# First weights and splits of the merge made one stage earlier, out-projection weights loaded during the merge

### Which function is being tuned?

```python
def layer_tail(x, y_a, y_b, w_br_a, w_br_b, w_merge, w_out, ln1_g, ln1_b,
               peer_wq, peer_keys, peer_u, peer_v, ln2_g, ln2_b):
    B, T, D = x.shape
    gates = jax.nn.sigmoid(jnp.einsum('btd,de->bte', x, w_merge)).reshape(B, T, 2, D)
    merged = gates[:, :, 0] * (y_a @ w_br_a) + gates[:, :, 1] * (y_b @ w_br_b)
    h = layer_norm(DN_ALPHA * x + merged @ w_out, ln1_g, ln1_b)
    return layer_norm(DN_ALPHA * h + peer_ffn(h, peer_wq, peer_keys, peer_u, peer_v), ln2_g, ln2_b)
```

### What was edited?

A new function places the merge's buffers before the sample attention. That stage now loads the weights of tiles 0 and 1 of both branches as it begins, casts the activations of branch 0 and their residuals in portions of four chunks behind groups 0 and 1 (residuals behind groups 1 and 2), and splits the weights of tile 0 behind groups 2 and 3. The merge splits only the activations of branch 1, and its first tile runs both token halves of branch 0 before those of branch 1. The out-projection weights get four buffers of their own, loaded by the merge behind the gate loads of tiles 3 and 5; the norm stage no longer loads them.

```diff
+def place_merge(s):
+
+    at = s.at
+    s.mw_raw = at("m_raw", 43296, [P, 2, 2, DC, P])
+    s.mw_lo = at("m_lo", 43296, [P, 2, 2, DC, P], F32R)
+    s.mw_hi = [at("m_hi0", 40064, [P, 2, DC, P], F32R), at("m_hi1", 14336, [P, 2, DC, P], F32R)]
+    s.y_raw = [s.yaT, s.ybT]
+    s.y_lo = [at("m_yalo", 5632, [P, DC, T], F32R), at("m_yblo", 25728, [P, DC, T], F32R)]
+    s.y_hi = [at("m_yahi", 1280, [P, DC, T], F32R), at("m_ybhi", 18688, [P, DC, T], F32R)]
+    s.mT = at("mT", 32640, [P, DC, T])
+    s.wo = [[at("wo0a", 47392, [P, 4, 512]), at("wo0b", 49440, [P, 4, 512])],
+            [at("wo1a", 30080, [P, 4, 512]), at("wo1b", 36992, [P, 4, 512])]]
+
...
+    place_merge(s)
...
+        @block.sync
+        def _(sp):
+            for q in range(2):
+                for m in range(2):
+                    sp.dma_start(s.mw_raw[:, q, m, :, :].rearrange("p c n -> p (c n)"), io.branch_tiles[q, m])\
+                      .then_inc(s.mw_in[q][m], 16)
 
...
+            def y_low(q):
+                for dc in range(4 * q, 4 * q + 4):
+                    dve.wait_ge(yh_done, dc + 1)
+                    dve.tensor_tensor(s.y_lo[0][:, dc, :], s.y_raw[0][:, dc, :], s.y_hi[0][:, dc, :].bitcast(F32), ALU.subtract)
...
                 turned(j)
+                if j < 3:
+                    y_low(j - 1)
+            for m in range(2):
+                dve.wait_ge(wh_done, m + 1)
+                dve.tensor_tensor(s.mw_lo[:, 0, m, :, :], s.mw_raw[:, 0, m, :, :], s.mw_hi[0][:, m, :, :].bitcast(F32), ALU.subtract)
             rows_out(3)
...
                 if j + 2 < 4:
                     exponentials(j + 2)
+                    for dc in range(4 * j, 4 * j + 4):
+                        act.copy(s.y_hi[0][:, dc, :], s.y_raw[0][:, dc, :]).then_inc(yh_done, 1)
+                if j == 2:
+                    for m in range(2):
+                        act.wait_ge(s.mw_in[0][m], 16)
+                        act.copy(s.mw_hi[0][:, m, :, :], s.mw_raw[:, 0, m, :, :]).then_inc(wh_done, 1)
...
-    w_raw = at("m_raw", 9984, [P, 2, 2, DC, P])
-    w_lo = at("m_lo", 9984, [P, 2, 2, DC, P], F32R)
-    w_hi = at("m_hi", 14336, [P, 2, 2, DC, P], F32R)
-    s.mT = mT = at("mT", 36992, [P, DC, T])
-    sg = at("m_gate", 41344, [P, 2, 2, T])
-    pr = at("m_prod", 43520, [P, 2, 2, HALF])
-    y_raw, y_lo = [s.yaT, s.ybT], [at("m_yalo", 5632, [P, DC, T], F32R), at("m_yblo", 25728, [P, DC, T], F32R)]
-    y_hi = [at("m_yahi", 32640, [P, DC, T], F32R), at("m_ybhi", 1280, [P, DC, T], F32R)]
-    s.wo = at("wo", 43520, [P, DC, D])
+    w_raw, w_lo, w_hi, mT = s.mw_raw, s.mw_lo, s.mw_hi, s.mT
+    sg = at("m_gate", 9984, [P, 2, 2, T])
+    pr = at("m_prod", 12160, [P, 2, 2, HALF])
+    y_lo, y_hi = s.y_lo, s.y_hi
...
         def _(sp):
             for q in range(DC):
-                for m in range(2):
-                    if q >= 2 and m == 0:
-
-                        sp.wait_ge(m_psum, 2 * (q - 1))
-                    sp.dma_start(w_raw[:, q % 2, m, :, :].rearrange("p c n -> p (c n)"), io.branch_tiles[q, m])\
-                      .then_inc(w_in[q % 2][m], 16)
                 if q >= 2:
-
+                    sp.wait_ge(m_psum, 2 * (q - 1))
+                    for m in range(2):
+                        sp.dma_start(w_raw[:, q % 2, m, :, :].rearrange("p c n -> p (c n)"), io.branch_tiles[q, m])\
+                          .then_inc(w_in[q % 2][m], 16)
                     sp.wait_ge(p_done, 2 * (q - 1))
                 for g in range(2):
                     sp.dma_start(sg[:, q % 2, g, :], io.gate_pre[g * DC + q]).then_inc(g_in[q % 2], 16)
+                if q in (3, 5):
+                    for c in range(2):
+                        src = io.w_out[512 * c:512 * (c + 1), 512 * (q // 5):512 * (q // 5 + 1)].rearrange("(c p) n -> p c n", p=P)
+                        sp.dma_start(s.wo[q // 5][c][:, :, :], src).then_inc(s.wo_in[q // 5], 16)
 
         @block.tensor
         def _(pe):
-            for u in range(2 * DC):
+            def product(u, m):
                 q, half = u // 2, u % 2
                 toks = slice(half * HALF, (half + 1) * HALF)
+                if half == 0 and q:
+                    pe.wait_ge(wl_done, 2 * q + m - 1)
+                out = ps[:, 2 * (u % 4) + m, 0:HALF]
+                for dc in range(DC):
+                    if u == 0 and m == 1:
+                        pe.wait_ge(yl_done, dc + 1)
+                    pe.matmul(out, w_hi[q % 2][:, m, dc, :], y_hi[m][:, dc, toks], start=(dc == 0), stop=False)
+                    pe.matmul(out, w_hi[q % 2][:, m, dc, :], y_lo[m][:, dc, toks], start=False, stop=False)
+                    last = pe.matmul(out, w_lo[:, q % 2, m, dc, :], y_hi[m][:, dc, toks], start=False,
+                                     stop=(dc == DC - 1))
+                if m == 1:
+                    last.then_inc(m_psum, 1)
+
+            for u, m in ((0, 0), (1, 0), (0, 1), (1, 1)):
+                product(u, m)
+            for u in range(2, 2 * DC):
                 if u >= 4:
 
                     pe.wait_ge(p_done, u - 3)
                 for m in range(2):
-                    if half == 0:
-                        pe.wait_ge(wl_done, 2 * q + m + 1)
-                    out = ps[:, 2 * (u % 4) + m, 0:HALF]
-                    for dc in range(DC):
-                        if u == 0:
-                            pe.wait_ge(yl_done, DC * m + dc + 1)
-                        pe.matmul(out, w_hi[:, q % 2, m, dc, :], y_hi[m][:, dc, toks], start=(dc == 0), stop=False)
-                        pe.matmul(out, w_hi[:, q % 2, m, dc, :], y_lo[m][:, dc, toks], start=False, stop=False)
-                        last = pe.matmul(out, w_lo[:, q % 2, m, dc, :], y_hi[m][:, dc, toks], start=False,
-                                         stop=(dc == DC - 1))
-                last.then_inc(m_psum, 1)
+                    product(u, m)
...
-            y_high(0)
-            high(0, 0)
-            high(0, 1)
-            y_high(1)
+                act.copy(w_hi[q % 2][:, m, :, :], w_raw[:, q % 2, m, :, :]).then_inc(wh_done, 1)
+
+            for dc in range(DC):
+                act.copy(y_hi[1][:, dc, :], s.y_raw[1][:, dc, :]).then_inc(yh_done, 1)
...
-            def y_low(m):
-                for dc in range(DC):
-                    dve.wait_ge(yh_done, DC * m + dc + 1)
-                    dve.tensor_tensor(y_lo[m][:, dc, :], y_raw[m][:, dc, :], y_hi[m][:, dc, :].bitcast(F32), ALU.subtract)\
-                       .then_inc(yl_done, 1)
-
-            y_low(0)
-            low(0, 0)
-            low(0, 1)
-            y_low(1)
+            for dc in range(DC):
+                dve.wait_ge(yh_done, dc + 1)
+                dve.tensor_tensor(y_lo[1][:, dc, :], s.y_raw[1][:, dc, :], y_hi[1][:, dc, :].bitcast(F32), ALU.subtract)\
+                   .then_inc(yl_done, 1)
...
-            for q in range(2):
-                src = io.w_out[:, q * 512:(q + 1) * 512].rearrange("(c p) n -> p c n", p=P)
-                sp.dma_start(s.wo[:, :, q * 512:(q + 1) * 512], src).then_inc(wo_in[q], 16)
...
                     if t == 0:
-                        pe.wait_ge(wo_in[q], 16)
+                        pe.wait_ge(s.wo_in[q], 32)
                     for dc in range(DC):
                         last = pe.matmul(ps[0:ROWS[t], 2 * (t % 2) + q, :], s.mT[:, dc, t * P:t * P + ROWS[t]],
-                                         s.wo[:, dc, q * 512:(q + 1) * 512], start=(dc == 0), stop=(dc == DC - 1))
+                                         s.wo[q][dc // 4][:, dc % 4, :], start=(dc == 0), stop=(dc == DC - 1))
...
+        s.mw_in = [[ctx.enter_context(nc.semaphore(f"mw_in{q}{m}")) for m in range(2)] for q in range(2)]
+        s.wo_in = [ctx.enter_context(nc.semaphore(f"wo_in{q}")) for q in range(2)]
```

More of the change, by code:

```diff
@@ L1467, in stage_attend_samples @@
         t_psum, t_dve, t_act, o_psum, o_done = sem("st_psum"), sem("st_dve"), sem("st_act"), sem("so_psum"), sem("so_done")
+        yh_done, wh_done = sem("sy_high"), sem("sw_high")
         ps = ctx.enter_context(nc.psum_tensor("ps_s", [P, 8, 512], F32))
         block = ctx.enter_context(nc.Block())
+        @block.sync
[4 more added lines that the diff above has]
+                      .then_inc(s.mw_in[q][m], 16)
         @block.gpsimd
@@ L1646, in stage_merge @@
     at = s.at
-    w_raw = at("m_raw", 9984, [P, 2, 2, DC, P])
-    w_lo = at("m_lo", 9984, [P, 2, 2, DC, P], F32R)
-    w_hi = at("m_hi", 14336, [P, 2, 2, DC, P], F32R)
-    s.mT = mT = at("mT", 36992, [P, DC, T])
-    sg = at("m_gate", 41344, [P, 2, 2, T])
-    pr = at("m_prod", 43520, [P, 2, 2, HALF])
-    y_raw, y_lo = [s.yaT, s.ybT], [at("m_yalo", 5632, [P, DC, T], F32R), at("m_yblo", 25728, [P, DC, T], F32R)]
-    y_hi = [at("m_yahi", 32640, [P, DC, T], F32R), at("m_ybhi", 1280, [P, DC, T], F32R)]
-    s.wo = at("wo", 43520, [P, DC, D])
+    w_raw, w_lo, w_hi, mT = s.mw_raw, s.mw_lo, s.mw_hi, s.mT
+    sg = at("m_gate", 9984, [P, 2, 2, T])
+    pr = at("m_prod", 12160, [P, 2, 2, HALF])
```

(32 more changed lines are left out.)

### What did one profiled run look like?

One profiled execution on the slowest core, in us unless ns is written; L12 is line 12 of the kernel. 1 busy time (PEld: TensorE's weight loads), 2 busy tenths in 40 slices (PEclk: granted clock), 3 DMA queues, 4 the chain that ended last, 5 costly groups with the idle time before them and its releaser, 6 DMA issues.

```text
span 2389.2 us, 33699 instructions
## 1 busy us (share of the span) xinstructions
PE 2226.0 (93%) x13094; PEld 1923.6 (81%) x13094; DVE 1500.6 (63%) x3076; ACT 964.2 (40%) x1699; POOL 887.3 (37%) x589
## 2 busy tenths in 40 slices
PE   5999979977998898999998998999999999999997
PEld 5798978767555796378998998999998787888886
DVE  3334232332775332537898997967636788988886
ACT  2122322220775320111334665666645454545452
POOL 1000223211110000001487674867757555655530
PEclk8999999986998598999999999999999999999999
DMA  5233323345100133333587897889998999999992
GB/s 183 79 135 109 108 92 119 110 145 127 63 1 2 55 136 133 125 94 112 174 294 267 282 318 245 298 320 355 341 332 327 392 392 380 387 396 385 385 363 114
DMA packets 190198, 518.01 MB, mean 217 GB/s; under 512 B 15652, under 2 KB 85400, under 8 KB 185304
## 3 DMA queue, kind: packets, MB, share of 16 engines
q1 hardware_dynamic: 139192, 331.33, 39.3%
q0 software_dynamic: 50848, 184.53, 21.0%
HBM read 446.18 MB, written 73.75 MB: 218 GB/s over the span
## 4 chain that ended last, share of the span: by engine, by line
PE 44%; DVE 7%; DMA 3%; issue 1%; ACT 1%; SPq 0%; POOL 0%; DVEq 0%; POOLq 0%
PE ps_e L2277 21%; PE ps_e L2299 5%; PE ps_e L2252 5%; PE ps_e L2248 5%; PE ps_e L2249 5%; PE ps_e L2269 3%; DMA u_raw<-in_peer_uT 2%; DVE row L2573 2%; PE ps_e L2237 1%; DMA e_gate<-gate_tables 1%; DVE oh L2514 1%; ACT one_b L2350 0%; DVE y_pack L2581 0%; DVE one_a L2558 0%; DVE oh L2509 0%
## 5 line engine op out<-in xcount | busy, mean ns | idle before, releaser
L2248 PE MATMUL ps_e<-hTh,u_hi 128*128 128x384 f32 x1024 | 357.2, 349 | 0.3 <-ACT gelu_out L2343 0.3
L2202 POOL DMA_INDIRECT row<-in_peer_v,sparse_idx x160 | 277.0, 1732 | 212.1 <-DVE y L2581 162.0
L2209 POOL TENSOR_TENSOR u_lo<-u_raw,u_hi 128x1024 fp32r<-128x1024 f32 x128 | 317.0, 2477 | 99.7 <-ACT u_hi L2337 97.2
L2249 PE MATMUL ps_e<-hTl,u_hi 128*128 128x384 f32 x1024 | 349.2, 341 | 0.0
L2277 PE MATMUL ps_e<-v_hi,w_hi 128*128 128x512 f32 x768 | 242.7, 397 | 4.8 <-DVE v_lo L2601 3.4
L2277 PE MATMUL ps_e<-v_lo,w_hi 128*128 128x512 f32 x768 | 240.6, 394 | 0.0
L2277 PE MATMUL ps_e<-v_hi,w_lo 128*128 128x512 f32 x768 | 240.6, 394 | 0.0
L2601 DVE TENSOR_TENSOR v_lo<-v_raw,v_hi 128x1024 fp32r<-128x1024 f32 x128 | 161.3, 1262 | 92.5 <-ACT v_hi L2376 92.5
L2202 POOL DMA_INDIRECT row<-in_peer_u,sparse_idx x150 | 157.8, 1052 | 120.4 <-DVE sparse_hid L2573 70.4
L2252 PE MATMUL ps_e<-hTh,u_lo 128*128 128x384 f32 x1024 | 201.1, 338 | 0.3 <-POOL u_lo L2209 0.3
L2248 PEld LDWEIGHTS ps_e<-hTh,u_hi 128*128 128x128 f32 x1024 | 196.0, 191 | 0.6 <-ACT u_hi L2337 0.6
(11 more groups left out here) (494 smaller groups left out, 4640.0 us busy)
## 6 DMA issues: line engine op xcount, KB each, us to landing
u_raw<-in_peer_uT SPq DMA_DIRECT2D x128, 512.0 KB
v_raw<-in_peer_v SPq DMA_DIRECT2D x32, 2048.0 KB
hidden_gelu<-gelu_out SPq DMA_DIRECT2D x64, 384.0 KB
gate_tables<-g_buf SPq DMA_DIRECT2D x48, 512.0 KB
e_gate<-gate_tables SPq DMA_DIRECT2D x32, 768.0 KB, 12.7
gelu_in<-hidden_gelu SPq DMA_DIRECT2D x32, 768.0 KB
w_raw<-in_w_tiles SPq DMA_DIRECT2D x45, 512.0 KB, 3.5
gw_raw<-in_merge_tiles SPq DMA_DIRECT2D x16, 512.0 KB, 3.7
```

Of the source, the lines that this page charges most:

```text
L2202: pool.indirect_dma_start(out=row[:, :], out_offset=None, in_=io.peer_u if i < U_END else io.peer_v, in_offset=bass.IndirectOffsetOnAxis(a ...
L2209: pool.tensor_tensor(u_lo[:, n % UB, :, :], u_raw[:, n % UB, :, :], u_hi[:, n % UB, :, :].bitcast(F32), ALU.subtract).then_inc(ul_done, 1)
L2248: pe.matmul(ps[:, n % 2, 0:TD], u_hi[:, n % UB, dc, :], hTh[:, dc, :], start=(dc == 0), stop=False)
L2249: pe.matmul(ps[:, n % 2, 0:TD], u_hi[:, n % UB, dc, :], hTl[:, dc, :], start=False, stop=False)
```

### How fast was the old version?

| what | value |
| --- | --- |
| median of three runs | 2388.49 us |
| the profiled execution's own time | 2390.85 us |
| its span | 2389.2 us |
| TensorE busy over the span | 2226.0 us (93%) |
| VectorE, ScalarE busy over the span | 1500.6 us (63%), 964.2 us (40%) |
| sample attention: TensorE busy in 780 to 797 us; granted clock | 16.28 of 17 us; 0.60 |
| 797 to 820 us: granted clock | 0.50 |
| merge, 818.50 to 825.20 us: TensorE busy; DMA share | 0.00 of 6.70 us; 0.88 |
| merge, 825.20 to 831.20 us: TensorE busy; granted clock | 5.98 of 6.00 us; 0.50 |
| merge, 831.20 to 922.00 us: TensorE busy; granted clock; DMA share | 90.80 of 90.80 us; 1.00; 0.30 |
| 922.00 to 936.00 us, across the barrier: TensorE busy; granted clock | 4.03 of 14.00 us; 0.68 |

### What did the forecast say?

The prediction took TensorE to set the pace where the change acts, standing still twice for work that could be done sooner. Its sum was 2388.5 - 6.9 (merge head) - 7.6 (norm head) = 2374.0 us, between 2368 and 2380.

### What happened to the run time?

The edit saved 0.72% of the run time.

The changed kernel takes 2375.16 us (median of five, 2367.56 to 2376.62) where the kernel before took 2388.49 us (2386.81 to 2393.23). The medians are 13.3 us apart. The ratio of the fast runs is 0.9928 with an interval of 0.9906 to 0.9949, so the kernel is faster; the ratio is an estimate of its own over the runs and not the quotient of the medians (0.9944), and of 2388.49 us it stands for 17.2 us (12.2 to 22.5).

What follows compares the result with a forecast made beforehand.

Steps and rivals of the forecast that it cites:

- the splits are the reason for the merge's late start: Merge head: with splits and first weights made in the sample attention, TensorE starts at the barrier, 6.9 us sooner.
- the moved work costs the sample attention nothing: Sample attention: portions of 2 to 3 us fit ScalarE's 8.14 and VectorE's 10.56 us waits for TensorE; nothing charged.
- the first products run at half clock either way: Merge start: the half-clock stretch of 6.0 us stays, since TensorE leaves the sample attention at half clock.
- branch 1's splits finish behind the first branch's 48 products: Merge's first tile: the second branch's casts (4.47 us) and residuals finish while the first branch's 48 products run.
- the out-projection weights loaded during the merge save 7.6 us at the norm's head: Norm head: with these weights loaded during the merge, TensorE starts near 926.8 instead of 934.47, 7.6 us less.
- perhaps up to 3 us more: Norm head: possible extra gain if the shorter gap spares some of the clock's fall; not in the sum.
- about 6 us of slack hide the 4 MB between the weight tiles: Merge: residuals start at 856.93, matching products only after 864.37, so about 6 us of slack covers the extra loads.
- the rival way in which the loads hold up tiles: Merge: two weight loads each hold TensorE 7.9 us; with splits costing about 14 us, 2404 us; slower had chance 0.02.
- the last stage only shifts: Stage after the norm: it follows behind a barrier and only shifts; no gain or cost in the sum.

### Why was the prediction right, and where a term was off?

The main cause: TensorE stood still twice for work that could be done sooner, and the change removes both waits. At the head of the merge it waited 8.31 us for the splits of the first branch and the first weights; it now waits 1.30 us, for the barrier, and the stretch from the stage before to the first product falls from 8.0 to 1.0 us. At the head of the norm it waited 9.97 us for 4 MB of out-projection weights; it now waits 2.13 us, and the stretch from the merge's last sum to the norm's first falls from 26.2 to 16.9 us. These 7.0 and 9.2 us, less 0.4 us by which the merge's inside was longer, are 15.8 us in the trace; the medians fell by 13.3 us, from 2388.49 to 2375.16, and the ratio of 0.9928 (0.9906 to 0.9949) stands for 17.2 us.

- Forecast: the splits are the reason for the merge's late start, and moving them is worth 6.9 us. It held, with 7.0 us. With the early loads and splits but the out-projection loads back in the norm the stretch was 1.0 us and the kernel took 0.9965 (0.9951 to 0.998) of the time before. With the weights loaded early but nothing split early it stayed at 8.0 us. So the transfer was not the wait; the casts on ScalarE and the residuals on VectorE were.
- Forecast: the moved work costs the sample attention nothing, since both engines wait there for TensorE. It held. VectorE did 7.3 us and ScalarE 6.2 us more in a stage that took 63.2 us before and 63.3 us after.
- Forecast: the first products run at half clock either way. It held: in the trace after 6.1 us of products ran at the lower level, as before. The page "TensorE: Matmul & The Clock Gate" of the Trainium skill says in its section "What's actually happening" that "the default state is throttled, and activity releases the throttle"; at the merge's products the trace agrees, with 0.50 granted as they began and 1.00 some 6 us into them. Being busy by the records was not enough for it before them, though: from 797 to 816 us TensorE was busy for 18.28 of 19.00 us at 0.50.
- Forecast: branch 1's splits finish behind the first branch's 48 products. They did, but the new order was not needed for it in the one trace that can tell: with the first tile's products in the old order, 24 of branch 0 before 24 of branch 1, TensorE did not wait for branch 1 either, and the next load came after the same 15.1 us.
- Forecast: the out-projection weights loaded during the merge save 7.6 us at the norm's head, "perhaps up to 3 us more" for the clock. This is the term that was mis-sized: it measured 9.2 us. The out-projection began 7.8 us sooner after the merge's last sum (1.2 in place of 9.0 us), and from there its first token tile was done 1.4 us sooner, since the clock came up 3.3 us into the products instead of 6.1. The forecast named this second part and left it out of the sum. What it gave as the reason, that the shorter gap spares some of the clock's fall, is not shown: the clock fell to 0.50 in both traces, at 926.9 us before and at 924.0 after. In all five traces of kernels with these loads moved 3.2 to 3.4 us of products ran at the lower level there, in the two of the kernel before 5.9 and 6.1; but with the splits moved and these loads left in the norm it was 4.1 us, behind a wait of 9.76 us, so the wait alone does not set it.
- Forecast: about 6 us of slack hide the 4 MB between the weight tiles. It held: TensorE had no wait inside the merge, and the rival way in which the loads hold up tiles did not happen. The tile loaded next behind the first two pieces had its residuals done at 868.9 us, 4.6 us before its products began at 873.5; for the same tile in the kernel before it was 4.8 us.
- Forecast: the last stage only shifts. Nothing shown speaks against it, but its own length scatters by as much as the gain's parts: from the norm's first sum to the end 1433.7 to 1444.5 us in the eight traces of all kernels, 1437.6 and 1435.2 in the two of the kernel before, 1437.5 and 1444.5 in the two with the out-projection loads alone moved.

The forecast sum of 14.5 us lies between the 15.8 of the traces and the 13.3 of the medians, and inside the interval of the ratio. That it came so near the medians is in part luck: the profiled pair carries +4.1 us ahead of the change and -3.9 us behind it, in instructions that did not change, and two sets of ten runs with the out-projection loads alone, on two chips, gave 0.9981 (0.9968 to 0.9993) and 0.995 (0.9933 to 0.9966) with the same 17.0 us in both traces. The stage marks settle where the time came from. Whether some executions give part of it back in the expert mixer stays open, because only the profiled ones can be looked into.

### What carries over to other kernels?

At each stage boundary, look at what releases the first instruction of the engine that sets the pace. If it is a load or a conversion that needs nothing from the stage just ended, start it in that stage, where the helper engines' own waits for the pacing engine show how much fits. Ask whether the load is the last of the chain: here the conversions were, and the early load alone bought nothing. For changes of half a per cent, compare marks at the stage boundaries in several traces, the untouched kernel's among them, since here they repeated to 0.1 us around the change between two traces of one kernel, where whole times scattered by several.

### What did the hardware show unexpectedly?

The length of the slow stretch at the start of dense products varies without a visible reason in the program. In the merge it was 6.0 to 6.1 us in seven traces and 2.9 us in the one with the out-projection loads left in the norm, which has the same instructions there as the changed kernel but for these loads. The Trainium skill's page "TensorE: Matmul & The Clock Gate", in "What's actually happening", says of the slow matmuls at a kernel's start that their number is "run-variable"; the starts behind the sample attention vary in this case too, with 2.9 and 6.1 us.

The second is that TensorE came out of the sample attention at the lower level although its records show it almost always at work. In the trace after, ahead of the merge:

```profile
797.00:816.00 19.00, 18.28 (x136) 16.43 (x136) 5.37 (x13) 0.94 (x2) 0.00 (x0) 0.50 0.00 1
```

18.28 of 19.00 us are busy, in products of 16 and 32 columns and in transposes, and the granted clock is 0.50. A stage that looks full in the busy column can hand a slow clock to the next.
